# MLA prompt attention over three groups in flight, with the sample part's preamble and first page loads inside it, and page key products issued ahead of the wait for scores

**Trace summary.** How to read it: one execution, slowest core, us unless ns; L and a number is a source line. 1 busy time by engine, 2 the same in 40 slices (tenths; PEclk the granted TensorE clock), 3 DMA queues, 4 the chain that set the end, 5 groups by cost and what they waited for, 6 DMA issues and landing times. The chain is left out here.

```text
span 2772.9 us, 48893 instructions
## 1 busy us (share of the span) xinstructions
PE 2462.6 (89%) x21191; PEld 2196.8 (79%) x21191; DVE 1511.1 (54%) x2446; ACT 1036.4 (37%) x1767; POOL 151.4 (5%) x191
## 2 busy tenths in 40 slices
PE   5989989997867999899998987579998979989999
PEld 4779769997545777789998965169997778958998
DVE  6476456544334767756434846365645666545543
ACT  3533134433323444445324641044432622324532
POOL 0000210000010000000000123400000000030000
PEclk8999889999868999999999976589999889979999
DMA  3320024434102122134433420524442321012442
GB/s 140 113 86 4 37 88 141 152 138 166 36 1 76 40 75 77 39 107 152 152 137 126 152 81 16 203 86 138 151 152 93 136 77 48 8 62 107 152 152 95
DMA packets 44565, 276.79 MB, mean 100 GB/s; under 512 B 5264, under 2 KB 5296, under 8 KB 14144
## 3 DMA queue, kind: packets, MB, share of 16 engines
q1 hardware_dynamic: 44112, 273.03, 27.7%
q0 software_dynamic: 240, 0.64, 0.1%
HBM read 257.40 MB, written 16.24 MB: 99 GB/s over the span
## 5 line engine op out<-in xcount | busy, mean ns | idle before, releaser
L337 PE MATMUL banks<-rounded,rounded 128*128 128x320 f32 x3184 | 1010.7, 317 | 72.5 <-DVE rounded L353 50.3
L338 PE MATMUL banks<-rounded,rounded 128*128 128x320 f32 x3184 | 993.8, 312 | 0.0
L339 PE MATMUL banks<-rounded,rounded 128*128 128x320 f32 x3184 | 993.4, 312 | 0.0
L327 DVE TENSOR_TENSOR rounded<-weight_ring,rounded 128x1024 fp32r<-128x1024 f32 x398 | 487.9, 1228 | 558.3 <-ACT rounded L320 558.2
L337 PEld LDWEIGHTS banks<-rounded,rounded 128*128 128x128 f32 x3184 | 607.8, 191 | 91.7 <-DVE rounded L353 55.6
L338 PEld LDWEIGHTS banks<-rounded,rounded 128*128 128x128 f32 x3184 | 608.1, 191 | 4.1 <-issue 0.2
L339 PEld LDWEIGHTS banks<-rounded,rounded 128*128 128x128 f32 x3184 | 607.2, 191 | 0.0
L320 ACT ACTIVATE rounded<-weight_ring 128x1024 fp32r<-128x1024 f32 x398 | 420.8, 1060 | 433.3 <-PE banks L339 406.1
L1081 PE MATMUL banks<-arena 64*64 64x64 f32 x4032 | 138.5, 220 | 9.4 <-PEq L709 6.6
L522 ACT ACTIVATE arena<-banks 128x320 f32<-128x320 f32 x128 | 55.9, 437 | 233.5 <-PE banks L339 233.5
L1081 PEld LDWEIGHTS banks<-arena 64*64 64x64 f32 x4032 | 128.2, 136 | 15.8 <-issue 13.7
(11 more groups left out here) (392 smaller groups left out, 2952.7 us busy)
## 6 DMA issues: line engine op xcount, KB each, us to landing
weight_ring<-in_panels SPq DMA_DIRECT2D x207, 1024.0 KB, 4.7
arena<-in_pages SPq DMA_DIRECT2D x64, 320.0 KB, 3.4
arena<-in_ssm SPq DMA_DIRECT2D x8, 1024.0 KB, 8.1
out_ssm_sample<-arena SPq DMA_DIRECT2D x8, 1024.0 KB, 5.3
arena<-in_wkv SPq DMA_DIRECT2D x2, 2048.0 KB, 8.3
out_wkv_sample<-arena SPq DMA_DIRECT2D x4, 1024.0 KB, 3.8
consts<-in_consts SPq DMA_DIRECT2D x1, 1704.5 KB, 9.8
residual<-in_x SPq DMA_DIRECT2D x1, 1280.0 KB, 5.8
```

The costliest lines, as they stand in the source:

```text
L327: self.k.nc.vector.tensor_tensor(self.k.w_lo[:, i % SPLIT], self.raw(i), self.k.w_hi[:, i % SPLIT].bitcast(F32), ALU.subtract)\
L337: mm(out, hi, x_hi, start=start, stop=False)
L338: mm(out, hi, x_lo, start=False, stop=False)
L339: return mm(out, lo, x_hi, start=False, stop=stop)
```

**Old kernel.**

| | us |
|---|---|
| median of 3 runs | 2778.77 (2774.82 to 2780.4) |
| the profiled execution | 2774.72 |
| its span | 2772.9 |
| prompt stage, from its first score product to the barrier at its end | 774.0 to 862.9 |
| sample stage, from there to the first product of the output stage | 862.9 to 1185.7 |
| TensorE matmul busy over the span | 2462.6 (89%) |
| VectorE busy | 1511.1 (54%) |
| ScalarE busy | 1036.4 (37%) |

**Reference program.**

```python
def mla_keys(c, w_uk, kn_norm):
    return rmsnorm(jnp.einsum('...r,rhd->...hd', c, w_uk), kn_norm)

def mla_attend(q_nope, q_pe, k_nope, k_pe, c, mask, w_uv):
    s = jnp.einsum('bqhd,bkhd->bhqk', q_nope, k_nope) + jnp.einsum('bqhd,bkd->bhqk', q_pe, k_pe)
    s = jnp.where(mask, s.astype(F32) * MLA_SCALE, -jnp.inf)
    p = jax.nn.softmax(s, axis=-1).astype(c.dtype)
    o_lat = jnp.einsum('bhqk,bkr->bqhr', p, c)
    return jnp.einsum('bqhr,rhd->bqhd', o_lat, w_uv)
...
# mla_prompt: one prompt of 256 tokens, causal, in two blocks of 128 queries
# mla_sample: 8 sequences of 8 new tokens, each over its own 8 pages of 128 past tokens and its 8 new ones
    def one_seq(args):
        pt, qn_s, qp_s, c_s, kp_s = args
        c_all = jnp.concatenate([pool_c[pt].reshape(n_past, MLA_KV_LORA), c_s.astype(pool_c.dtype)], axis=0)
        kp_all = jnp.concatenate([pool_kp[pt].reshape(n_past, MLA_ROPE), kp_s.astype(pool_kp.dtype)], axis=0)
        kn_all = mla_keys(c_all, w_uk, kn_norm)
        return mla_attend(qn_s[None], qp_s[None], kn_all[None], kp_all[None], c_all[None], mask, w_uv)[0]
```

**Change tried.**

- Prompt: the tile of scores is threefold (S), and TensorE's order in one step is now scores(g), transposes of g-1, value products of g-2. The tiles move to other places, so that the last 8 of the 16 page buffers are free.
- The 8 pages of the first sequence are loaded in the prompt stage. The sample's latent queries go behind scores(0), the keys of the new tokens behind scores(1), the copy of the weights and the other preparation of the sample between the groups on the other engines; three pages are split into their rounded parts there too.
- Sample: the preamble is gone but for the root and the spread of the new tokens' norms, the latter behind tile 5. Pages are split three ahead where it was two. The wait for the scores of tile n-2 stands behind the 12 key products, where it stood ahead of them.

```diff
+    S = [k.at(ML["REST"], 4, 256)] + [k.at(ML_OL + 1024 * i, 4, 256) for i in range(2)]
+    PT = [k.normed[:, 1024 * i:1024 * i + 1024].rearrange("p (a b) -> p a b", a=8) for i in range(2)]
+    QM = [k.normed[:, 2048:2560].rearrange("p (a b) -> p a b", a=4), k.at(ML_WUK_HI + 2048, 4, P)]
...
+        @block.sync
+        def _(sp):
+            for kt in range(NPG):
+                page = sp.value_load(k.table[0:1, kt:kt + 1], min_val=0, max_val=POOL - 1)
+                sp.dma_start(pages[:, NPG + kt, :], io["pages"][bass.ds(page, 1), :, :].rearrange("a p n -> (a p) n"))\
+                    .then_inc(first_pages, 16)
...
-            def values(g):
+            def turns(g):
                 qt = g // 4
                 pe.wait_ge(*vec_did.at("p", g))
                 if g:
                     pe.wait_ge(*act_did.at("pt", g - 1))
+                else:
+                    pe.wait_ge(*act_did.at("ql"))
                 for i in range(4):
                     for kt in range(qt + 1):
                         ins = nc.tensor.transpose(k.ps[:, 4 + i // 2, ((i % 2) * 2 + kt) * P:((i % 2) * 2 + kt + 1) * P],
-                                                  S[g % 2][:, i, kt * P:(kt + 1) * P], k.const("ident"))
+                                                  S[g % 3][:, i, kt * P:(kt + 1) * P], k.const("ident"))
                 ins.then_inc(*pe_did.tick("pt", g))
+
+            def values(g):
+                qt = g // 4
                 pe.wait_ge(*act_did.at("pt", g))
                 if g >= 2:
                     pe.wait_ge(*act_did.at("o", g - 2))
+                else:
+                    pe.wait_ge(*act_did.at("sq_new"))
                 for i in range(4):
                     h, f, r = head(g, i)
                     for kt in range(qt + 1):
@@ -1737,11 +1767,32 @@
                                  PT[g % 2][:, 2 * i + kt, :], start=kt == 0, stop=kt == qt)
                 ins.then_inc(*pe_did.tick("o", g))
 
-            for g in range(NG + 1):
+            def sample_queries():
+                for rc in range(2):
+                    for h, f, r in HEAD_ROWS:
+                        ins = mm(k.ps[:, 4 + 2 * rc + h % 2, f * 64:(f + 1) * 64], wukT[r, f, rc * P:(rc + 1) * P],
+                                 QN[r, f, TP:T], start=True, stop=True)
+                ins.then_inc(*pe_did.tick("ql"))
+
+            def sample_keys():
+                pe.wait_ge(*act_did.at("ql"))
+                for half in range(2):
+                    for rc in range(2):
+                        ins = mm(k.ps[0:64, 6 + half, :], CN[:, rc, TP:T], wuk[:, rc, half * 512:half * 512 + 512],
+                                 start=rc == 0, stop=rc == 1)
+                ins.then_inc(*pe_did.tick("kraw_new"))
+
+            for g in range(NG + 2):
                 if g < NG:
                     scores(g)
-                if g:
-                    values(g - 1)
+                if g == 0:
+                    sample_queries()
+                if g == 1:
+                    sample_keys()
+                if 1 <= g <= NG:
+                    turns(g - 1)
+                if g >= 2:
+                    values(g - 2)
...
+                if g == 1:
+                    pool.wait_ge(*pool_did.at("qm", g))
+                    nc.gpsimd.memset(QX, 0.0).then_inc(*pool_did.tick("qx0"))
+                    pool.wait_ge(*pool_did.at("qx0"))
...
-                    vec.wait_ge(*pe_did.at("pt", g - 2))
+                if g >= 3:
+                    vec.wait_ge(*pe_did.at("pt", g - 3))
...
+                if g == 2:
+                    vec.wait_ge(*act_did.at("sq_new"))
+                    v.tensor_reduce(ss_all, SQ[0:64, :].rearrange("p (a b) -> p a b", a=HEADS), AX, ALU.add)
+                    vec.wait_ge(*pool_did.at("qx0"))
+                    for a in range(4):
+                        rows = slice(32 * a, 32 * a + 32)
+                        v.tensor_copy(QX[rows, :, :].rearrange("p b (g a q) -> p g a b q", g=4, a=4)[:, :, a, :, :],
+                                      QP[rows, :, TP:T].rearrange("p g (b q) -> p g b q", b=NB))
+                if g == 3:
+                    vec.wait_ge(*act_did.at("wuk_hi"))
+                    v.tensor_tensor(wuk_lo, wuk, wuk_hi.bitcast(F32), ALU.subtract)
+                if g in (5, 6, 7):
+                    q = g - 5
+                    vec.wait_ge(*act_did.at("ct_hi", q))
+                    v.tensor_tensor(CT_LO(k, q), pages[:, NPG + q, 256:512], CT_HI(k, q).bitcast(F32), ALU.subtract)
...
-            def out(g):
+            def turned(g):
                 act.wait_ge(*pe_did.at("pt", g))
                 if g >= 2:
                     act.wait_ge(*pe_did.at("o", g - 2))
@@ -1812,16 +1882,36 @@
                                        k.ps[:, 4:6, :].rearrange("p a b -> p (a b)").rearrange("p (a b) -> p a b", a=8)[:, kt::2, :],
                                        ACT.Copy)
                 ins.then_inc(*act_did.tick("pt", g))
+
+            def out(g):
                 act.wait_ge(*pe_did.at("o", g))
                 f = (g % 4) * 2
                 s.activation(OT[:, f:f + 2, (g // 4) * P:(g // 4 + 1) * P],
                              k.ps[:, 6 + g % 2, 0:256].rearrange("p (a b) -> p a b", a=2), ACT.Copy).then_inc(*act_did.tick("o", g))
 
-            for g in range(NG + 1):
+            s.activation(wuk_hi, wuk, ACT.Copy).then_inc(*act_did.tick("wuk_hi"))
+            for g in range(NG + 2):
+                if g == 0:
+                    act.wait_ge(*pe_did.at("ql"))
+                    for rc in range(2):
+                        for par in range(2):
+                            ins = s.activation(QL[:, rc, :, :].rearrange("p b (h q) -> p h b q", h=HEADS)[:, par::2, :, :],
+                                               k.ps[:, 4 + 2 * rc + par, :].rearrange("p (f b q) -> p f b q", f=KT, b=NB), ACT.Copy)
+                    ins.then_inc(*act_did.tick("ql"))
                 if g < NG:
                     exps(g)
-                if g:
-                    out(g - 1)
+                if g == 1:
+                    act.wait_ge(*pe_did.at("kraw_new"))
+                    s.activation(SQ[0:64, :], k.ps[0:64, 6:8, :].rearrange("p a b -> p (a b)"), ACT.Square).then_inc(*act_did.tick("sq_new"))
+                if 1 <= g <= NG:
+                    turned(g - 1)
+                if g >= 2:
+                    out(g - 2)
+                if g in (4, 5, 6):
+                    q = g - 4
+                    if q == 0:
+                        act.wait_ge(first_pages, 16 * NPG)
+                    s.activation(CT_HI(k, q), pages[:, NPG + q, 256:512], ACT.Copy).then_inc(*act_did.tick("ct_hi", q))
...
+    slot = lambda b, kt: (b + 1) % 2 * NPG + kt
...
-        if kt < 6:
-            return [b * NPG + kt + 2]
-        return [(b + 1) * NPG + kt - 7] if kt > 6 and b + 1 < NB else []
+        if kt < 5:
+            return [b * NPG + kt + 3]
+        if b + 1 == NB or kt < 7:
+            return []
+        return [(b + 1) * NPG] if kt == 7 else [(b + 1) * NPG + 1, (b + 1) * NPG + 2]
...
-            for rc in range(2):
-                for h, f, r in HEAD_ROWS:
-                    ins = mm(k.ps[:, 2 * rc + h % 2, f * 64:(f + 1) * 64], wukT[r, f, rc * P:(rc + 1) * P],
-                             QN[r, f, TP:T], start=True, stop=True)
-            ins.then_inc(*pe_did.tick("ql"))
-            for half in range(2):
-                for rc in range(2):
-                    ins = mm(k.ps[0:64, 4 + half, :], CN[:, rc, TP:T], wuk[:, rc, half * 512:half * 512 + 512],
-                             start=rc == 0, stop=rc == 1)
-            ins.then_inc(*pe_did.tick("kraw_new"))
-            pe.wait_ge(*vec_did.at("rk_all"))
-            for b in range(NB):
-                ins = mm(k.ps[0:TS, 6, 16 * b:16 * b + 16], k.const("ident")[0:64, TS * b:TS * b + TS], rk_all, start=True, stop=True)
-            ins.then_inc(*pe_did.tick("rk_new"))
-            pe.wait_ge(*act_did.at("ql"))
-            pe.wait_ge(*vec_did.at("qx"))
...
-                if n >= 2:
-                    pe.wait_ge(*vec_did.at("s", n - 2))
                 if kt < NPG:
                     q = b * NPG + kt
                     if q >= 2:
                         pe.wait_ge(*act_did.at("sq", q - 2))
-                    pe.wait_ge(*vec_did.at("ct_lo", q))
+                    if q >= 3:
...
                     ins.then_inc(*pe_did.tick("kraw", q))
+                if n >= 2:
+                    pe.wait_ge(*vec_did.at("s", n - 2))
                 sc = k.ps[0:m, 4 + n % 2, :]
                 for rc in range(2):
...
+                    if b == 0 and kt == 5:
+                        pe.wait_ge(*vec_did.at("rk_all"))
+                        for a in range(NB):
+                            ins = mm(k.ps[0:TS, 6, 16 * a:16 * a + 16], k.const("ident")[0:64, TS * a:TS * a + TS], rk_all,
+                                     start=True, stop=True)
```

(144 more changed lines are left out.)

**Effect.** Run time stayed within half a per cent, down by 0.39%.

The kernel after the change takes 2768.46 us (median; 2755.01 to 2773.07), the kernel before 2777.38 us (2772.69 to 2782.17) in the same comparison. The ratio is 0.9961, with a 95% interval of 0.9952 to 0.9970: faster by 0.4%, about 9 us, where 26 us were forecast. The profiled execution has a span of 2767.1 us, against 2772.9.

The account below looks back on a forecast made before the run. The prediction took TensorE to bound the sample stage and a TensorE, VectorE and ScalarE chain the prompt stage. Its gains, 13 + 4 + 9 = 26 us, gave about 2753 us, range 2741 to 2764.

Parts of the forecast that it names:

- the prompt: Prompt stage: value products no longer wait for ScalarE's copy, latent queries delay the chain; net gain about 4 us.
- the preamble: Start of the sample stage: key products can start right behind the barrier, so about 13 us go.
- waiting for ScalarE's copy: Prompt stage: products by values wait 7.6 us in all for this copy and need no longer wait.
- the stops ahead of the transposes: Prompt stage: TensorE's 24.2 us wait for VectorE's normalisation was forecast to stay.
- The latent queries: Prompt stage: 3.79 us of work between scores(0) and scores(1), delaying the chain by about that much.
- The turn between sequences: Seven handovers in the sample stage: key products cover TensorE's 2.27 us waits, gaining 8 to 9 of 15.9 us.
- VectorE is late and hardly starts earlier: Turns between sequences: VectorE hardly starts earlier, so the previous sequence's exponentials come late against the earlier products.
- ahead of the values: Turns between sequences: TensorE should wait again before the previous sequence's values, an estimated 1 us a sequence.
- A higher clock: Denser prompt stage: together with all 15.9 us of the turns it would give some 2742 us.

**Why the prediction was wrong.**

**The main cause.** The change was forecast to save 26 us and saved 9. It moved a wait in TensorE's order past the twelve key products of a tile, and the next instruction that needs VectorE, the transpose of the maxima of the previous sequence, stands right behind that tile. Where one of the eight sequences hands over to the next, seven times in all, a stop of TensorE of 2.27 us became one of 2.2 us. With the wait moved alone, in the kernel before, the time was that of before (ratio 1.0, 0.9991 to 1.0010). With the wait put back in the changed kernel it took 2764.8 us against 2768.5. With the transpose and all that follows from it one tile later, the changed kernel took 2749.0 us; some 4.5 us of these 19.4 lie in the end of the stage, which is left open below.

Added up in the profiles, against the forecast of 26 us: the prompt and the preamble gave 2.3 us more than forecast, the seven turns lost 4.2 us where 9 were to be gained, a new stop in the first sequence cost 3.1 us, and the end of the sample stage with the start of the output stage 4.3 us. That leaves 7.7 us.

**The preamble, forecast 13 us, and the prompt, forecast 4 us: right.** From the first score product of the prompt to the first page key product it took 102.6 us before and 83.3 us after, 19.3 us less against 17: 13.6 us from the preamble, 5.7 us from the prompt. In the prompt the 7.6 us of waiting for ScalarE's copy went, and the stops ahead of the transposes fell only from 24.2 to 21.6 us, as was argued: VectorE still normalises a group behind the masking of the next. The latent queries were taken at 3.79 us and took 7.09 us there, as they ran at the lower clock (0.50); even so the prompt gained more than forecast. What made up for them was not tried, so that much of this hit is luck.

**The turn between sequences, forecast 9 of 15.9 us: the step that failed.** It was argued that VectorE is late and hardly starts earlier, which is true: with the wait moved alone it began the maxima 33.4 us behind the first key product, and 33.7 us before. The wait was then looked for ahead of the values, at 1 us a sequence. It is at the transpose of the maxima, at the full 2.2 us, 15.3 us in all where 15.9 stood before. The profile before had it: the maxima ended at 912.54 and the transpose ran at 912.74, with 0.2 us to spare, so with VectorE no earlier TensorE could not gain more than this by coming 2.27 us earlier. With the move alone the stops were 1.9 us, 0.4 us shorter, and the falls of the clock behind them took that back. The forecast followed the scores through the turn and left out this one instruction.

**The clock, left out of the sum at the turns: a loss.** A higher clock was named only as a possible gain in the prompt. Behind a stop of 2.2 us between sequences the granted clock fell from 1.0 to 0.5 (2.4 to 1.2 GHz), and a stretch from one transpose of the maxima to the next took 38.0 us where it took 36.4 without the fall. Before, this followed four of seven stops, after the change six. With eight products that nobody reads in each stop, the clock stayed at 1.0, the six stretches took 36.5 us each, and the kernel took 2756.4 us: 12 us less with more work. The Trainium skill, TensorE: Matmul & The Clock Gate, "HAM oscillation — how this bites in real kernels", describes bursts that each start cold because a wait stands between them, though with a longer wait, for a DMA. The trace agrees in this, with VectorE as what is waited for; here a wait of 2.2 us did it at six turns of seven. "What's actually happening" on the same page of the Trainium skill says that the gate goes by how busy TensorE has been, at two levels only; in stretches of 2 us around a stop the lowest clock here was 0.50 and the highest 1.00, and the filled stops fit this.

**A stop that nobody forecast.** The norms of the new tokens are spread by TensorE and copied by VectorE. Both pieces were moved out of the preamble to tile 5 of the first sequence. On VectorE the copy stands behind the scores of tile 5, and TensorE needs it right behind its own tile 5. It stood 2.68 us, and the clock fell to 0.53 behind it. With both moved to tile 3, the stretch from the first key product to the first transpose of the maxima took 35.2 us where it took 39.2, and the kernel 2759.2 us. Of these 9.3 us less, 4.0 are the stop and its fall; another 3.1 came in the turns, where four falls of the clock were left of six.

**Left open.** The last values and the first products of the output stage took 4.3 us more after the change, at a clock of 0.50 where it was 0.70. This differs between kernels (0.50 to 0.71) with the same instructions there; what sets it wasn't tried. It makes up about a quarter of what the forecast missed. Nor was a kernel run with both the later transpose and the earlier norms.

**What to carry to other kernels.**

When a wait is moved later in an engine's order, find the next instruction that depends on the same late engine and see how long it had to spare before the change: that, and not the length of the wait, is the gain. When a small piece is moved out of a preamble, place its producer ahead of the long chain of the tile behind which its consumer stands. And where the clock falls behind a stop of a busy TensorE, add the products that then run at the lower clock: here a stop of 2.2 us with a fall behind it cost 2.2 + 1.6 = 3.8 us.

**What the runs showed of the hardware.**

Work without any use made the kernel faster. Eight products of 128 columns in each of seven stops of 2.2 us kept the granted clock at 1.0, and the kernel took 12.1 us less, 9.1 of them in the seven turns. And stops of nearly the same length had a fall of the clock behind them at some turns and at others none. At 2.2 to 2.3 us it was four of seven in the kernel before, six of seven in the kernel after, five of seven with the wait put back and four of seven with the norms earlier; at 1.9 us, with the wait moved alone, it was seven of seven. In the 17 runs of the kernel after, the time went from 2755 to 2773 us and the mean granted clock from 0.914 to 0.907; that the stops between sequences make this difference is not shown, as one execution was profiled.
